# Block B0 of the convolution summed chunk by chunk beside kv, with x loaded first and the kv tiles among those of W_ada

### Which function is being tuned?

```python
mod = silu(c) @ w_ada + b_ada                       # 6 * 1024 columns
h = rms_norm(x, g_pre_mix) * (1.0 + scale1) + shift1
q_lat, kv_lat, k_rope, z, xbc, dt_raw, gate_a, gate_b = split(h @ w_in)
attn = mla_attention(q_lat, kv_lat, k_rope, ...) @ w_o_attn
xbc = silu(causal_depthwise_conv(xbc, conv_w, conv_b))   # X: 16 blocks of 128, B: 8, C: 8
ssm = mamba2_ssd(z, xbc, dt_raw, ...) @ w_o_ssm
merged = sigmoid(gate_a) * attn + sigmoid(gate_b) * ssm
x = x + gate1 * rms_norm(merged @ w_out, g_post_mix)
x = x + gate2 * rms_norm(relu(h2 @ w_ff1) ** 2 @ w_ff2, g_post_mlp)
```

### Which lines change?

The tiles of kv and B0 stand among those of W_ada in the stream. kv's four, and B0's, have fixed places in the split buffers. B0 is summed into bank `M2` in the kv loop, three matmuls a chunk. SyncE issues x first; c, con, vec and pos are issued by ScalarE. The angles are computed by VectorE at the end of the step `kd`, and their sines by ScalarE at `qrms`. The first piece of cw moves behind B1, and its matmuls into `M2` wait until the taps of B0 are done.

```diff
-    order = [("c_rep",), ("rmsx",), ("kv_in",), ("rep_x",), ("h",), ("kv",)]
+    order = [("c_rep",), ("rmsx",), ("rep_x",), ("h",), ("kv",)]
...
-    links = [[("fold", "ql", 0)], [("qrms",)], [("qrep",), ("lat_t",)], [("uq",), ("dt_own",)],
-             [("qn_t",), ("dt_sum",), ("qr_t",)], [("uk",), ("kr_t",), ("seg",)]]
+    links = [[], [("fold", "ql", 0)], [("qrms",), ("dt_own",)], [("qrep",), ("lat_t",)], [("uq",), ("dt_sum",)],
+             [("qn_t",), ("qr_t",)], [("uk",), ("kr_t",), ("seg",)]]
...
-        if fill and filled * Y_FILL < (at + 1) * pieces_in:
+        if at and fill and filled * Y_FILL < (at + 1) * pieces_in:
...
     elif _s[0] == "h":
-        _units = [("ada", _j, 0, True) for _c in range(KC) for _j in (KC + _c, _c)]
-    elif _s[0] == "kv_in":
-        _units = [("kv", 0, _h, False) for _h in range(KV_UNITS)]
+        for _c in range(KC):
+            _units += [("ada", KC + _c, 0, True), ("ada", _c, 0, True)]
+            if _c < KV_UNITS:
+                _units += [("kv", 0, _c, False)] + [("B", 0, 0, False)] * (_c == 0)
...
-    _to = min(_last + RING - (KV_UNITS - 1 if _s[0] == "kv" else 1), len(SPLITS) - 1)
+    _to = min(_last + RING - (2 if _s[0] == "kv" else 1), len(SPLITS) - 1)
...
+    def pre_bank(n):
+
+        return (W[(n - 1) % 2], w_free[(n - 1) % 2], (n - 1) // 2 + 2) if n else (M2, S["b0_free"], 1)
...
@@ sync
-        sp.dma_start(c_row, a["c"]).then_inc(S["c_in"], 16)
-        sp.dma_start(pos[:, :], a["pos"]).then_inc(S["pos_in"], 16)
-        sp.dma_start(con[:, 0:CON_EARLY], a["con"][:, 0:CON_EARLY]).then_inc(S["con_in"], 16)
         for q in range(4):
             sp.dma_start(xt[:, 2 * q:2 * q + 2, :], a["xt"][:, 2 * q:2 * q + 2, :]).then_inc(x_in[q], 16)
-        sp.dma_start(vec[:, :], a["vec"]).then_inc(S["vec_in"], 16)
...
@@ tensor, in the loop over k of kind == "kv"
+                    for m, (wx, hx) in enumerate(((whi, hhi), (whi, hlo), (wlo, hhi))):
+                        ins = pe.matmul(M2[:, :], half_of(wx, b0, k * P, P), hx[:, k, :], start=k == 0 and m == 0,
+                                        stop=k == KC - 1 and m == 2)
...
@@ tensor, kind == "pre"
-                pe.wait_ge(w_free[n % 2], n // 2 + 1)
-                out = W[n % 2]
+                out, freed, count = pre_bank(n)
+                pe.wait_ge(freed, count - 1)
...
@@ tensor, kind == "mm", ahead of cw's matmuls into M2
+                if name == "cw" and u0 == 0:
+                    pe.wait_ge(S["b0_free"], 1)
...
@@ scalar
+        act.dma_start(c_row, a["c"]).then_inc(S["c_in"], 16)
+        act.dma_start(con[:, 0:CON_EARLY], a["con"][:, 0:CON_EARLY]).then_inc(S["con_in"], 16)
+        act.dma_start(vec[:, :], a["vec"]).then_inc(S["vec_in"], 16)
+        act.dma_start(pos[:, :], a["pos"]).then_inc(S["pos_in"], 16)
...
             elif kind == "kv":
-                for tb in range(TB):
+                for tb in (2, 3, 0, 1):
...
+            elif kind == "qrms":
+                act.wait_ge(S["trig"], 1)
+                act.activation(sin[:, :, :], sin[:, :, :], ACT.Sin).then_inc(S["trig_act"], 1)
+                act.activation(cos[:, :, :], cos[:, :, :], ACT.Sin).then_inc(S["trig_act"], 1)
...
@@ vector
             if kind == "rmsx":
-                angles()
-                for c in range(1, KC):
+                for c in range(1, KC - 2):
...
                     modulate(c, c_ps[:, :])
+                    for s in ((SPLIT_AT["kv", 0, 0], SPLIT_AT["B", 0, 0]) if c == 0 else
+                              (SPLIT_AT["kv", 0, c],) if c < KV_UNITS else ()):
+                        lo_of(dve, s, S["w_lo"])
...
@@ vector, at the end of kind == "kd"
+                angles()
...
@@ vector, kind == "conv"
-                    ins.then_inc(S["cv_tap"] if m < 2 * (TAPS - 1) - 1 else w_free[n % 2], 1)
+                    ins.then_inc(S["cv_tap"] if m < 2 * (TAPS - 1) - 1 else freed, 1)
```

More of the change, by code:

```diff
@@ L121 @@
 KV_UNITS = KC // KV_ROWS
+KV_LEN = KV_ROWS * KVD
+EARLY_SPLITS = KV_UNITS + 1
 FIRST_ADA = 2 * KC
@@ L162, in fill_in @@
             if step[1] == "cw":
-                later[1].append(("ct",))
+                later[1].insert(0, ("ct",))
     pieces_in = len(fill)
@@ L232 @@
         _units = [(_s[0], 0, _h, True) for _h in range(2)]
-    elif _s[0] == "pre":
+    elif _s[0] == "pre" and _s != ("pre", "B", 0):
         _units = [(_s[1], _s[2], 0, False)]
@@ L248, in split_of, with split_before, split_at @@
         return SPLIT_AT["kv", 0, KV_UNITS - 1]
-    if step[0] == "pre":
+    if step[0] == "pre" and step != ("pre", "B", 0):
         return SPLIT_AT[step[1], step[2], 0]
     return None
+def split_before(s):
+    if s >= EARLY_SPLITS + RING:
+        return s - RING
+    if s >= EARLY_SPLITS:
+        return [SPLIT_AT["kv", 0, _p] for _p in range(1, KV_UNITS)][s - EARLY_SPLITS] \
+            if s < EARLY_SPLITS + KV_UNITS - 1 else SPLIT_AT["B", 0, 0]
+    return None
+def split_at(s):
+    if STREAM[SPLITS[s]][0] == "kv":
+        return STREAM[SPLITS[s]][2] * KV_LEN
+    return (RING - 1 if s < EARLY_SPLITS else (s - EARLY_SPLITS) % RING) * UNIT
 def of_later_ada(u):
@@ L284 @@
     _to = max(_to, _last)
-    if _i < ORDER.index(("kv_in",)):
+    if _i < ORDER.index(("kv",)):
         _to = -1
-    elif _i < ORDER.index(("kv",)):
-        _to = KV_UNITS - 1
     SPLIT_BY.append(max(_to, SPLIT_BY[-1] if SPLIT_BY else -1))
@@ L507, in program @@
                  "q_sq", "q_inv", "q_n", "qr_v", "s_neg", "s_exp", "p_norm", "cv_acc", "cv_out",
-                 "cv_tap", "kv_used", "kv_done", "turn_done", "turn_free", "b_own_v", "xdt_v", "xd_v",
+                 "cv_tap", "b0_free", "kv_used", "kv_done", "turn_done", "turn_free", "b_own_v", "xdt_v", "xd_v",
                  "st_done", "st_v", "cb_m",
@@ L551, in unit_len, with half_of @@
         return UNIT_USED.get(STREAM[SPLITS[s]][0], UNIT)
+    def half_of(w, s, c0, n):
+        at = split_at(s) + c0
+        return w[:, :, :].rearrange("p r n -> p (r n)")[:, at:at + n]
     def hi_of(act, s):
         landed(act, SPLITS[s])
-        if s >= RING:
-            used(act, SPLITS[s - RING])
+        if split_before(s) is not None:
+            used(act, SPLITS[split_before(s)])
         n = unit_len(s)
-        act.activation(whi[:, s % RING, 0:n], raw[:, SPLITS[s] % RAW, 0:n], ACT.Copy).then_inc(S["w_hi"], 1)
+        act.activation(half_of(whi, s, 0, n), raw[:, SPLITS[s] % RAW, 0:n], ACT.Copy).then_inc(S["w_hi"], 1)
     def lo_of(eng, s, done):
@@ L562, in lo_of @@
         n = unit_len(s)
-        eng.tensor_tensor(wlo[:, s % RING, 0:n], raw[:, SPLITS[s] % RAW, 0:n],
-                          whi[:, s % RING, 0:n].bitcast(F32), ALU.subtract).then_inc(done, 1)
+        eng.tensor_tensor(half_of(wlo, s, 0, n), raw[:, SPLITS[s] % RAW, 0:n],
+                          half_of(whi, s, 0, n).bitcast(F32), ALU.subtract).then_inc(done, 1)
     def free_a(pe, step, n=0):
@@ L586, in gemm_bank_free @@
         if (name, n) in TAIL_GEMMS:
-            pe.wait_ge(w_free[TAIL_GEMMS.index((name, n)) % 2], len(PRE_ORDER) // 2 + 1)
+            b = TAIL_GEMMS.index((name, n)) % 2
+            pe.wait_ge(w_free[b], (len(PRE_ORDER) - b) // 2 + 1)
         before = [i for i in range(j) if gemm_bank(*GEMM_ORDER[i]) is gemm_bank(name, n)]
@@ L710, in _ @@
                 out = free_a(pe, step)
-                pe.wait_ge(S["sqx_used"], KC - 1)
-                for tb in range(TB):
-                    ins = pe.matmul(out[:, tb:tb + 1], sq_sum[:, tb * P:(tb + 1) * P], ones[:, 0:1], start=True,
-                                    stop=True)
+                pe.wait_ge(S["sqx_used"], KC - 3)
+                for part in range(3):
+                    if part:
+                        pe.wait_ge(S["sq_x"], KC - 2 + part)
+                    src = sqx[:, part - 1, :] if part else sq_sum
+                    for tb in range(TB):
+                        ins = pe.matmul(out[:, part * TB + tb:part * TB + tb + 1], src[:, tb * P:(tb + 1) * P],
+                                        ones[:, 0:1], start=True, stop=True)
                 ins.then_inc(S["a_done"], 1)
@@ L740, in _ @@
                         lo_ready(pe, s)
+                    b0 = SPLIT_AT["B", 0, 0]
+                    if k == 0:
+                        lo_ready(pe, b0)
                     pe.wait_ge(S["h_lo"], k + 1)
-                    at_k = slice(k % KV_ROWS * KVD, (k % KV_ROWS + 1) * KVD)
                     for tb in range(TB):
                         for n, (hx, wx) in enumerate(((hhi, whi), (hhi, wlo), (hlo, whi))):
-                            ins = pe.matmul(outs[tb][:, 0:KVD], hx[:, k, tb * P:(tb + 1) * P], wx[:, s % RING, at_k],
+                            ins = pe.matmul(outs[tb][:, 0:KVD], hx[:, k, tb * P:(tb + 1) * P],
+                                            half_of(wx, s, k % KV_ROWS * KVD, KVD),
                                             start=k == 0 and n == 0, stop=k == KC - 1 and n == 2)
@@ L750, in _ @@
```

(44 more changed lines are left out.)

### Where does the old version spend its time?

One profiled execution on the slowest core, in us unless ns is written; L12 is line 12 of the kernel. 1 busy time (PEld: TensorE's weight loads), 2 busy tenths in 40 slices (PEclk: granted clock), 3 DMA queues, 4 the chain that ended last, 5 costly groups with the idle time before them and its releaser, 6 DMA issues.

```text
span 454.9 us, 5345 instructions; the slowest of 8 cores (449.4 to 454.9 us)
## 1 busy us (share of the span) xinstructions
PE 402.4 (88%) x1933; PEld 239.5 (53%) x1933; DVE 209.1 (46%) x441; ACT 134.2 (30%) x219; POOL 112.5 (25%) x79
## 2 busy tenths in 40 slices
PE   3347679999799999999999999999988987899995
PEld 1346546647636676666766666675344542333331
DVE  4789153544925756657559575735531012100001
ACT  3644554425162333222242223212212021011000
POOL 0187453314303254323244334401000000000000
PEclk9999999999959999999999999999989898699998
DMA  7999999664627869998789777799996599999992
GB/s 185 290 326 325 331 317 334 229 252 139 186 93 210 250 218 265 306 264 240 237 252 296 214 271 216 231 279 322 335 337 205 147 288 331 327 342 319 334 328 103
DMA packets 33580, 119.13 MB, mean 262 GB/s; under 512 B 3857, under 2 KB 4497, under 8 KB 33554
## 3 DMA queue, kind: packets, MB, share of 16 engines
q1 hardware_dynamic: 33554, 118.78, 83.1%
HBM read 118.51 MB, written 0.26 MB: 261 GB/s over the span
## 4 chain that ended last, share of the span: by engine, by line
PE 62%; issue 16%; DMA 9%; DVE 7%; SPq 4%; ACT 2%; POOL 0%; POOLq 0%; DVEq 0%; ACTq 0%
PE bank L760 26%; PE bank L821 15%; DMA raw<-in_w 9%; PE bank L780 3%; SPq L666 3%; PE c_ps L773 2%; DVE raw L1199 2%; PE bank L935 2%; PE bank L950 2%; PE bank L885 2%; DVE cv L1289 1%; PE bank L794 1%; PE bank L936 1%; PE bank L792 1%; PE bank L829 1%
## 5 line engine op out<-in xcount | busy, mean ns | idle before, releaser
L760 PE MATMUL bank<-h_parts,whi 128*128 128x512 f32 x384 | 121.5, 398 | 2.4 <-POOL wlo L563 2.4
L563 POOL TENSOR_TENSOR wlo<-raw,whi 128x1024 fp32r<-128x1024 f32 x24 | 63.7, 2655 | 138.6 <-ACT whi L558 138.6
L760 PEld LDWEIGHTS bank<-h_parts,whi 128*128 128x128 f32 x384 | 70.2, 188 | 35.7 <-issue 18.7
L760 PE MATMUL bank<-h_parts,wlo 128*128 128x512 f32 x192 | 74.9, 390 | 0.0
L1289 DVE SCALAR_TENSOR_TENSOR cv<-bank,vec,cv 128x255 f32<-128x255 f32 (+1 forms) x144 | 58.3, 471 | 18.9 <-ACT cv L1049 18.9
L1199 DVE CUSTOM_DVE_ANT_0 raw<-raw,c_rep,vec 128x1024 f32<-128x1024 f32 x32 | 51.6, 1639 | 0.0
L821 PE MATMUL bank<-raw,h_own 128*64 128x512 f32 (+1 forms) x192 | 42.5, 569 | 0.0
L760 PEld LDWEIGHTS bank<-h_parts,wlo 128*128 128x128 f32 x192 | 36.0, 188 | 8.0
L558 ACT ACTIVATE whi<-raw 128x1024 fp32r<-128x1024 f32 (+1 forms) x28 | 28.5, 1016 | 16.8 <-DMA raw<-in_w 16.6
L1247 DVE TENSOR_SCALAR ms_own<-bank 128x1 f32<-128x1 f32 x3 | 0.5, 154 | 69.7 <-PE bank L990 69.7
L1056 ACT ACTIVATE cv<-cv 128x512 f32<-128x512 f32 x24 | 15.2, 632 | 50.5 <-DVE cv L1289 50.5
(11 more groups left out here) (233 smaller groups left out, 503.0 us busy)
## 6 DMA issues: line engine op xcount, KB each, us to landing
raw<-in_w SPq DMA_DIRECT2D x173, 512.0 KB, 9.1
late<-in_w SPq DMA_DIRECT2D x44, 512.0 KB, 15.2
xt<-in_xt SPq DMA_DIRECT2D x4, 512.0 KB, 7.6
raw<-in_w SPq DMA_DIRECT2D x4, 352.0 KB, 12.5
con<-in_con SPq DMA_DIRECT2D x1, 454.0 KB, 17.7
x_own<-in_xo SPq DMA_DIRECT2D x1, 256.0 KB, 17.1
out<-tmp SPq DMA_DIRECT2D x2, 128.0 KB, 1.8
row<-in_row SPq DMA_DIRECT2D x1, 160.0 KB, 16.9
```

What stands on the lines that cost most here:

```text
L563: eng.tensor_tensor(wlo[:, s % RING, 0:n], raw[:, SPLITS[s] % RAW, 0:n], whi[:, s % RING, 0:n].bitcast(F32), ALU.subtract).then_inc(done, 1)
L760: ins = pe.matmul(out[:, :], wx[:, s % RING, cols], hx[:, k, :], start=k == 0 and m == 0, stop=k == KC - 1 and m == 2)
```

### How long did it take before?

| what | us |
|---|---|
| time, median of 3 (lowest, highest) | 455.74 (455.37 to 456.77) |
| the profiled execution's own time | 456.75 |
| its span on the slowest core (all cores) | 454.9 (449.4 to 454.9) |
| TensorE matmuls busy | 402.4 (88%) |
| VectorE, ScalarE, GpSimd busy | 209.1, 134.2, 112.5 |
| first load of x issued by SyncE | 1.98 |
| kv's last matmul starts; ql's first | 52.11; 52.36 |
| B0's matmuls start; its tile's high part starts | 56.69; 53.09 |
| ScalarE's copy-out of the kv banks starts | 54.05 |
| ScalarE's copy-out of B0's bank starts | 69.41 |

### Faster or slower?

The edit cost 0.83% of the run time.

The changed kernel takes 460.24 us (median of 5, 458.47 to 470.79), the kernel before 455.75 us (median of 5, 455.37 to 456.77). The ratio is 1.0083, with a 95% interval of 1.0061 to 1.0106: slower, by 0.8%. One of the five runs (470.79) had one die at a lower clock; the ratio leaves it out, and so do the times given for the experiments, some of which had many such runs.

The account below looks back on a forecast made before the run. The weight stream sets the pace to about 70 us, then full TensorE; cw's last matmuls end at 78.6 against 73.5 before, 5.1 us later, which the rest passes on: 460.7 us predicted, range 456.3 to 465.0.

Parts of the forecast that it names:

- the main cause: Behind B1, cw's first piece waits for B0's taps, behind VectorE's 4.9 us of angles; bank free near 77.5.
- h ends 0.4 us later, and kv 1.1 us later: Weight stream: B0's tile ahead of the last W_ada tile, 1.7 us, delays h about 0.4 us and kv about 1.1 us.
- the 5.4 us that B0 saves by going into the gaps of kv: kv loop: B0's 24 matmuls, about 5.4 us, go into TensorE's gaps there and are won.
- x is issued 1.3 us earlier: Start of the queue: x's loads are issued 1.3 us earlier, counted among what is won.
- The copy-out of the kv banks held by X0's split: Behind kv: ScalarE splits B1 and X0 (landing near 58.8) before copying kv banks out; B1 starts near 60.7.
- The rest, full of matmuls, passes it on: After cw's first piece: the remaining work passes on the 5.1 us delay, less or more a microsecond for the queue's start.
- the forecast's mark of 73.5: Kernel before: B1's start at 68.05 and about 5.5 us of its matmuls, the end the changed kernel's 78.6 is compared with.

### Why was the prediction right, and where it was not?

The forecast was 460.7 us, slower; 460.24 us was measured. The side and the main cause were right; three of its steps were not. That the number came within half a microsecond is in part luck: the loss up to the block X0 was larger than forecast, and a part of it that the forecast did not expect to see again came back later.

**The main cause: right.** The changed kernel is slower because TensorE waits 9.0 us for the bank that B0 and cw share, while VectorE computes the angles and then B0's taps, and because the granted clock falls to 1.2 GHz in that wait and stays there for 5.9 us of work behind it. The forecast's numbers make the wait some 9 us (B1 done at 66.2, about 2 us of cw's matmuls into other banks, the bank free at 77.5). It was 9.0 us, up to 79.3, on the slowest core, and 6.1 to 9.0 (median 7.9) over the eight. On the slowest core VectorE got to dt at 70.7 instead of 68.5, since the tile of X1 was split at 66.06, 2.5 us later than the forecast's 63.59; the six taps took 2.4 us, not 3.0. Moving only the angles shows the cause: put into VectorE's idle time between h and kv, they left a wait of 3.5 us and a ratio to the kernel before of 0.9985 (0.9944 to 1.0026), against 1.0083 (1.0061 to 1.0106); put behind the taps, they left waits of 1.5 to 3.7 us and times of 452.1 and 452.9 us.

**"h ends 0.4 us later, and kv 1.1 us later": wrong.** kv's last matmul starts 5.9 us later (57.98 against 52.11). The forecast let the tile stream pace the stage. But the change gives VectorE the low parts of the kv tiles and of B0 in that stage. A kv tile's low part takes 1.38 us there, where four took 3.32 us before, 0.83 each, with only one small operation on GpSimd beside them; a chunk takes 4.22 us. This used up the 5.4 us that B0 saves by going into the gaps of kv. All the same kv, B0 and ql ended 2 us earlier as a group, 60.3 against 62.4, as the wait of 2.4 us for the low part of B0's tile went away.

**"x is issued 1.3 us earlier": true, and worth nothing.** x's first load was issued at 0.73 instead of 1.98, but ScalarE's last two squares began at 14.95 us, when x's last part had landed; before, the last square began at 14.69, held by VectorE's sums and not by x. The inverse of x's norm was copied at 22.96 instead of 22.15.

**The copy-out of the kv banks held by X0's split: right, with the size off.** X0's split was forecast at 58.8 and came at 60.74, so B1 began at 62.65 instead of 60.7.

**"The rest, full of matmuls, passes it on": wrong.** The forecast had X0 start at 78.6 and put the whole loss at 5.1 us (455.74 and 5.1 make 460.8; it gave 460.7). X0 started at 81.2, 7.7 us after the forecast's mark of 73.5 for the same work before (in the trace that work ended at 73.8). The work from 79.3 to 85.2 us ran at 1.2 GHz, which cost some 3 us (half of 5.9). The clock was not in the forecast at all. About 4.5 us of the loss were left at the end, so the rest did not pass it on: some of it came back. The kernel before had its own 1.2 GHz stretch between 90 and 150 us, 6.6 us on every core, behind a wait of 2.84 us on most of them; the changed kernel has one on only four cores (4.8 to 6.6 us). Its idle time from 300 us on is 15.2 us instead of 17.3, as a wait of TensorE for VectorE's `zs` fell from 2.6 to 0.6 us. That does not come from the moved links (17.1 us with them alone in the kernel before, 15.5 with the old ones in the changed kernel); which other part of the change it comes from is not shown. Nor is it settled why a core has the stretch or not. Two cores of the kernel before lost the same 6.6 us with no wait over 0.7 us there, half of it while TensorE was busy without a break. Moving the links alone took it off five of eight cores in the kernel before (450.6 to 450.9 us), yet putting the links back in the changed kernel did not make it slower (ratio 1.0044, 1.0011 to 1.0077).

In the changed kernel's 9.0 us wait the granted clock fell from 1.00 (to 74 us) to 0.50 (from 76 us), after TensorE had stood idle since 70.3 us. Behind the wait pairs of matmuls took 1.05 to 1.22 us up to 85 us, and 0.61 from 86 us on. The page "TensorE: Matmul & The Clock Gate" of the Trainium skill, section "What's actually happening", has TensorE at 1.2 GHz by default and has activity release it to 2.4 GHz. The trace agrees.

### What carries over to other kernels?

Before work is moved behind a stage, ask what stands in the same engine's order behind it and which buffer that frees: 4.9 us of angles that nobody waited for came onto TensorE's path, because the release of a shared bank stood behind them. The engine had 11.2 us of idle time just ahead (VectorE's wait up to 64.35), and with the same work there the wait was 3.5 us instead of 9.0. Count a wait of TensorE together with the slow clock behind it, and check whether a stage is still paced by the loads once another engine has been given work in it.

A change of several parts is worth taking apart even when its cause is found. With the angles out of the way the changed kernel was only level with the kernel before (ratio 0.9985), so no run shows that summing B0 beside kv pays by the end; the kernel before with nothing but the attention's links moved stood at 0.9843 (0.9738 to 0.9948).

### What did the runs show of the hardware?

An instruction of VectorE and one of GpSimd can hold each other up. With the angles in the idle time, one of VectorE's short operations fell on a GpSimd split. VectorE, then GpSimd, of that kernel:

```profile
55.28 0.24 DVE L1288 TENSOR_SCALAR sin<-sin 128x160 f32<-128x160 f32 x1
55.56 2.44 DVE L1289 TENSOR_SCALAR sin<-sin 128x160 f32<-128x160 f32 x1
```

```profile
55.51 2.39 POOL L586 TENSOR_TENSOR wlo<-raw,whi 128x1024 fp32r<-128x1024 f32 x1 [1.17 <-ACT whi L581]
```

The operation of 0.24 us took 2.44 us, until GpSimd's had ended at 57.90. In the changed kernel's h stage GpSimd's product of x with its inverse takes 1.93 us beside a low part of VectorE's (31.27) and 1.29 us in the later chunks that have none (43.98). The Trainium skill has this on the page "SBUF — State Buffer", section "Who interferes with whom": an instruction of VectorE with two SBUF inputs, or in a two-port mode, and one of GpSimd that reads SBUF contend for a shared pair of ports, which one of them holds for its whole instruction. The trace agrees, with 2.44 us against 0.24.

A load of 2.5 KB can be the one that waits: issued fourth by ScalarE, beside x and the weight tiles, the positions landed 13.0 us after issue.
